# A hybrid attention layer on eight cores: norm weights as one row, and a new order of the first tiles and of one exchange

**Trace summary.** One profiled execution on the slowest core, in us unless ns is written; L12 is line 12 of the kernel. 1 busy time (PEld: TensorE's weight loads), 2 busy tenths in 40 slices (PEclk: granted clock), 3 DMA queues, 4 the chain that ended last, 5 costly groups with the idle time before them and its releaser, 6 DMA issues.

```text
span 681.8 us, 11427 instructions; the slowest of 8 cores (678.2 to 681.8 us)
## 1 busy us (share of the span) xinstructions
PE 659.1 (97%) x4504; PEld 625.2 (92%) x4504; DVE 505.8 (74%) x724; ACT 392.8 (58%) x608; POOL 90.7 (13%) x94
## 2 busy tenths in 40 slices
PE   3999999999999999999999999999999999999995
PEld 2999989999999999999999999999998777788884
DVE  4878887666756776576577567665797899998975
ACT  5664744554545546355555545454566886787762
POOL 2220010042014101400510141033000000000000
PEclk9999999999999999999999999999999999999998
DMA  8842223013202300230151033113459899999991
GB/s 255 284 147 73 62 63 117 9 32 111 107 1 80 108 32 19 75 124 2 40 147 33 1 83 104 32 32 84 162 165 343 274 315 321 323 306 319 328 300 63
DMA packets 41270, 93.38 MB, mean 137 GB/s; under 512 B 4720, under 2 KB 18032, under 8 KB 39680
## 3 DMA queue, kind: packets, MB, share of 16 engines
q1 hardware_dynamic: 41120, 92.56, 43.5%
q10 hardware_dynamic: 96, 0.09, 0.0%
HBM read 87.85 MB, written 0.52 MB: 130 GB/s over the span
## 4 chain that ended last, share of the span: by engine, by line
PE 73%; issue 19%; DMA 2%; DVE 2%; ACT 1%; POOL 1%; SPq 0%; POOLq 0%; ACTq 0%; DVEq 0%
PE banks L592 9%; PE banks L591 9%; PE banks L593 9%; PE banks L571 8%; PE banks L570 8%; PE banks L572 8%; PE banks L649 3%; PE banks L672 2%; PE banks L631 2%; PE banks L630 2%; PE banks L543 1%; PE banks L544 1%; PE banks L545 1%; DMA w_raw<-in_w_units 1%; PE banks L667 1%
## 5 line engine op out<-in xcount | busy, mean ns | idle before, releaser
L591 PE MATMUL banks<-w_lo,hn_hi 128*128 128x256 f32 (+1 forms) x520 | 147.5, 284 | 0.0
L592 PE MATMUL banks<-w_hi,hn_lo 128*128 128x256 f32 (+1 forms) x520 | 147.0, 283 | 0.0
L593 PE MATMUL banks<-w_hi,hn_hi 128*128 128x256 f32 (+1 forms) x520 | 146.9, 283 | 0.0
L570 PE MATMUL banks<-hn_hi,w_lo 128*128 128x344 f32 (+1 forms) x384 | 124.9, 325 | 0.0
L571 PE MATMUL banks<-hn_lo,w_hi 128*128 128x344 f32 (+1 forms) x384 | 123.2, 321 | 0.0
L572 PE MATMUL banks<-hn_hi,w_hi 128*128 128x344 f32 (+1 forms) x384 | 122.9, 320 | 0.0
L593 PEld LDWEIGHTS banks<-w_hi,hn_hi 128*128 128x128 f32 (+1 forms) x520 | 97.6, 188 | 0.5
L592 PEld LDWEIGHTS banks<-w_hi,hn_lo 128*128 128x128 f32 (+1 forms) x520 | 97.3, 187 | 0.4
L591 PEld LDWEIGHTS banks<-w_lo,hn_hi 128*128 128x128 f32 (+1 forms) x520 | 97.3, 187 | 0.5
L1042 DVE TENSOR_TENSOR w_lo<-w_raw,w_hi 128x1024 fp32r<-128x1024 f32 x56 | 69.4, 1241 | 6.7 <-ACT w_hi L725 6.4
L570 PEld LDWEIGHTS banks<-hn_hi,w_lo 128*128 128x128 f32 x384 | 72.3, 188 | 0.0
(11 more groups left out here) (240 smaller groups left out, 1444.3 us busy)
## 6 DMA issues: line engine op xcount, KB each, us to landing
hn_raw<-in_w_rows SPq DMA_DIRECT2D x31, 1024.0 KB, 12.3
w_raw<-in_w_units SPq DMA_DIRECT2D x58, 512.0 KB, 5.1
f_raw<-in_w_rows SPq DMA_DIRECT2D x10, 1024.0 KB, 12.7
att<-in_x SPq DMA_DIRECT2D x6, 512.0 KB, 11.6
rope<-rope SPq DMA_DIRECT2D x62, 43.0 KB, 1.9
first_raw<-in_w_rows SPq DMA_DIRECT2D x2, 1024.0 KB, 8.7
rope<-in_w_units SPq DMA_DIRECT2D x3, 512.0 KB, 5.0
mask<-in_w_units SPq DMA_DIRECT2D x3, 512.0 KB, 7.6
```

The costliest lines, as they stand in the source:

```text
L570: pe.matmul(out, lo(slot, k, P), x_hi, start=(k == 0), stop=False)
L591: pe.matmul(out, x_hi, lo(slot, k % 4, 2 * P), start=(k == 0), stop=False)
L592: pe.matmul(out, x_lo, hi(slot, k % 4, 2 * P), start=False, stop=False)
L593: mm = pe.matmul(out, x_hi, hi(slot, k % 4, 2 * P), start=False, stop=(k == KT - 1))
```

**Starting point.**

| what | before |
|---|---|
| profiled execution, time | 683.65 us |
| its span on the slowest core | 681.8 us |
| spans of the eight cores | 678.2 to 681.8 us |
| TensorE busy | 659.1 us (97%) |
| VectorE busy | 505.8 us (74%) |
| ScalarE busy | 392.8 us (58%) |
| GpSimd busy | 90.7 us (13%) |
| granted TensorE clock, eight cores | 0.996 to 0.997 of full |
| first meta tile: issue to landing | 1.17 us to 6.14 us |
| norm weights spread over 128 rows: 512 KB | issued at 1.63 us, 6.3 us to landing |
| first exchange of unit 1: the DMA part | from 88.95 us for 3.77 us |
| GpSimd's sine product behind it | from 92.86 us for 1.24 us |
| VectorE's cosine product of the same size | from 92.75 us for 0.53 us |

**Reference program.**

```python
def rmsnorm(x, g):
    y = xf * lax.rsqrt(jnp.mean(xf * xf, axis=-1, keepdims=True) + EPS)
    return (y * g.astype(jnp.float32)).astype(x.dtype)
...
hn = rmsnorm(h, norm_mix_g[layer])
proj = hn @ w_in[layer]
qa, ka, va, qb, kb, vb, ga, gb = jnp.split(proj, split_idx, axis=-1)
qa = rope(...); ka = rope(...)
oa, ob = differential attention, stick-breaking attention     # block by block
oa = rmsnorm(oa, subln_g[layer]) * (1.0 - lam_init)
merged = jax.nn.sigmoid(ga) * (oa @ w_out_a) + jax.nn.sigmoid(gb) * (ob @ w_out_b)
h = h + merged @ w_out
hm = rmsnorm(h, norm_mlp_g[layer])
h = h + jnp.square(jax.nn.relu(hm @ w_up)) @ w_down
return rmsnorm(h, norm_final_g)[:, N_META:]
```

**Patch.** The norm weights come as one row of 1,024 (4 KB) on ScalarE's queue, in place of 128 rows on SyncE's; TensorE multiplies it by a row of ones into two banks, and VectorE copies these into the tile that holds the weights. The meta tile's load goes ahead of the first full tile's. ScalarE's and VectorE's splits of slots 0 and 1 move, as do tile 2's square and tile 1's turn, which now stands between the two halves of the meta tile's value product. In unit 1, the first exchange is issued one slot load earlier, GpSimd's first sine product moves to VectorE, and two of VectorE's low parts move behind the rotation.

```diff
--- before.py
+++ after.py
@@ -60,7 +60,8 @@
 GATE_RAW = RAW + 2
 EARLY = 4
 LOADS_BEHIND = {1: (0, 1), 3: (2,), 5: (3,)}
-SPLITS_BEHIND = {0: (0, 1), 2: (2,), 3: (3,)}
+SPLITS_BEHIND = {2: (2,), 3: (3,)}
+GAIN_AT = 32
 FIRST_ORDER = (4, 5, 2, 3, 0, 1)
 SLOT_BEHIND = {6: 2, 7: 3, 8: 0, 9: 1}
 FIRST_SLOTS = {i: n for n, i in enumerate(FIRST_ORDER)}
@@ -283,6 +284,7 @@
 
 
     x_loaded, g_loaded, squared = s.sems("x_loaded", KEY_TILES + 1), s.sem("g_loaded"), s.sem("squared")
+    row_ones, gain_spread, gain_copied = s.sem("row_ones"), s.sem("gain_spread"), s.sem("gain_copied")
     mean_eps, rooted = s.sem("mean_eps"), s.sem("rooted")
     scaled, n_turned = s.sem("scaled"), s.sem("n_turned")
     n_hi_done, n_lo_done = s.sem("n_hi_done"), s.sem("n_lo_done")
@@ -313,12 +315,13 @@
     gate_done, gate_copied = s.sem("gate_done"), s.sem("gate_copied")
 
     S_BANKS, T_BANK, O_BANK = (4, 5, 6), 3, 7
+    GAIN_BANKS = (3, 2)
     N_BANKS = ((6, 7), (4, 5))
     norm_tiles = ["meta"] + list(range(SEQ // P - 1)) + ["q", SEQ // P - 1]
 
     x_bufs = [mask[:, 0:D], att[:, 0, 0:D], att[:, 1, 0:D], att[:, 2, 0:D], att[:, 3, 0:D], outs[:, 0, :], outs[:, 1, :],
               att[:, 0, 0:D], att[:, 1, 0:D], att[:, 4, 0:D]]
-    gain = x_rows[:, :]
+    gain, gain_row, ones_row = x_rows[:, :], mask[GAIN_AT:GAIN_AT + 1, 0:D], o_part[GAIN_AT:GAIN_AT + 1, 0, :]
     junk = s.sb("junk", [P, D])
     meta_stack = s.sb("meta_stack", [P, KT, LOW_AT + META], F32R)
     meta_low, meta_sum = junk[0:META, 4 * P:6 * P], junk[0:META, 6 * P:8 * P]
@@ -432,9 +435,8 @@
                 sp.wait_ge(w_lo_done, n + 1 - (GATE_RAW if n >= FIRST_GATE + RAW else RAW))
             sp.dma_start(raw(n)[0], a["w_units"][FIRST_ORDER[n] if n < UNIT_SLOTS else n]).then_inc(raw(n)[1], 16)
 
+        load_x(0)
         load_x(1)
-        load_x(0)
-        sp.dma_start(gain, a["norm_mix_g"]).then_inc(g_loaded, 16)
         for n in range(1, len(norm_tiles)):
             if n >= 7 and n < 9:
                 sp.wait_ge(n_turned, 2 * (n - 6) + 2)
@@ -472,9 +474,13 @@
             if u == 3:
                 sp.wait_ge(scaled, len(norm_tiles))
                 sp.dma_start(x_rows[:, :], a["x_rows"]).then_inc(rows.x_loaded, 16)
-            for n in range(first + 3, first + 6):
+            for n in range(first + 3, first + 5):
                 load_w(n)
-            swap(u, 0)
+            if u == 1:
+                swap(u, 0)
+            load_w(first + 5)
+            if u > 1:
+                swap(u, 0)
             load_w(first + 6)
             swap(u, 1)
             swap(u, 2)
@@ -672,10 +678,14 @@
                     mm = pe.matmul(out, val, at[:, ring, :, q], start=(t == 0), stop=(t == KEY_TILES - 1))
             mm.then_inc(valued, 1)
 
+        pe.wait_ge(row_ones, 1)
+        pe.wait_ge(g_loaded, 16)
+        for half in range(2):
+            pe.matmul(ps[:, GAIN_BANKS[half], :], ones_row, gain_row[:, half * BANK:(half + 1) * BANK], start=True, stop=True).then_inc(gain_spread, 1)
+
         pe.wait_ge(ident_made, 1)
 
         turn_tokens(0)
-        turn_tokens(1)
 
         items = iter(ITEMS + [None])
         item = next(items)
@@ -687,6 +697,8 @@
                     part(u, p, half)
                 elif half:
                     gate_slot(p)
+                if u == 0 and half == 0 and p == P_V:
+                    turn_tokens(1)
                 if u == 0 and half and p in TURN_BEHIND:
                     turn_tokens(TURN_BEHIND[p])
                 while item is not None and item[:2] == (u, (p, half)):
@@ -870,13 +882,18 @@
             act.wait_ge(o_summed, u + 1)
             act.activation(o_part[:, 0, :], outs[:, 0, u * P:(u + 1) * P], ACT.Square, accum_out=o_ssum[:, u:u + 1]).then_inc(o_squared, 1)
 
+        act.dma_start(gain_row, a["norm_mix_g"]).then_inc(g_loaded, 16)
         square(0)
         square(1)
+        split(0)
         for n in range(len(norm_tiles)):
+            if n == 1:
+                split(1)
+                square(2)
             tokens_high(n)
             for slot in SPLITS_BEHIND.get(n, ()):
                 split(slot)
-            if n + 2 < len(norm_tiles):
+            if 0 < n < len(norm_tiles) - 2:
                 square(n + 2)
             if 2 <= n <= 4:
                 values_high(0, n - 2)
@@ -1201,12 +1218,21 @@
             take(dve, u, "B1")
             values_low(u, 8)
 
+        dve.memset(o_part[:, 0, :], 1.0).then_inc(row_ones, 1)
         dve.memset(ones[:, :], 1.0).then_inc(zeroed, 1)
         dve.memset(words(v[:, 0, :, :, :].rearrange("p h x c -> p (h x c)")), 0.0).then_inc(zeroed, 1)
         dve.memset(minus_half[:, :], -0.5).then_inc(zeroed, 1)
         dve.memset(words(meta_stack[:, :, :].rearrange("p k c -> p (k c)")), 0.0).then_inc(zeroed, 1)
-        dve.wait_ge(g_loaded, 16)
-        for n in range(len(norm_tiles)):
+        for half in range(2):
+            dve.wait_ge(gain_spread, half + 1)
+            dve.tensor_copy(gain[:, half * BANK:(half + 1) * BANK], ps[:, GAIN_BANKS[half], :]).then_inc(gain_copied, 1)
+        dve.wait_ge(gain_copied, 2)
+        scale(0)
+        split(0)
+        tokens_low(0)
+        scale(1)
+        split(1)
+        for n in range(2, len(norm_tiles)):
             scale(n)
             if n:
                 tokens_low(n - 1)
@@ -1276,12 +1302,13 @@
         rotate_queries(dve, 1)
         take(dve, 0, "B1")
         split(slot_no(1, S_V))
+        turned_low(0, "B0", 0)
         times_cos(1, 0)
+        times_sin(dve, 1, 0)
         add_sin(1, 0)
-        turned_low(0, "B0", 0)
+        turned_low(1, "q", 0)
         split(slot_no(1, S_V + 1))
         keys_a_low(1, 0)
-        turned_low(1, "q", 0)
         times_cos(1, 1)
         add_sin(1, 1)
         turned_low(0, "B0", 1)
@@ -1395,8 +1422,8 @@
         pool.wait_ge(tables, 3 * 16)
         for c in range(2):
             times_sin(pool, 0, c)
-        pool.wait_ge(q_tables, 2 * 16)
-        for c in range(len(K_CHUNKS)):
+        pool.wait_ge(ka_added, 4)
+        for c in range(1, len(K_CHUNKS)):
             times_sin(pool, 1, c)
         take(pool, 1, "B0")
         for u in range(2, UNITS):
@@ -1880,7 +1907,7 @@
     cos, sin = rope_tables()
     x = np.ascontiguousarray(get["x"][0])
     shared = {
-        "x": x, "meta_tokens": get["meta_tokens"], "norm_mix_g": np.broadcast_to(get["norm_mix_g"].reshape(1, D), (P, D)),
+        "x": x, "meta_tokens": get["meta_tokens"], "norm_mix_g": get["norm_mix_g"].reshape(1, D),
         "w_units": unit_slots(get["w_in"][0]),
         "w_rows": row_slots(*(get[k][0] for k in ("w_out_a", "w_out_b", "w_out", "w_up", "w_down"))),
         "cos_k": cos, "sin_k": sin,
```

**Predicted.** TensorE, busy for 97% of the span, was taken to bound the kernel. Gains of 1.5 us (start) and 0.7 us (exchange), less 0.2 us, made 2.0 us from some 684 us: 682.0 us, between 679.4 and 684.8 us.

**Effect.** Change in run time: +0.37%.

The changed kernel took 686.48 us (median of 11 runs), the kernel before 684.74 us; the ratio is 1.0037, with a 95% interval of 1.0027 to 1.0047; by the ratio it is about 2.5 us slower. In the profiled execution the eight spans went from 678.2-681.8 us to 679.0-684.3 us.

What follows compares the result with a forecast made beforehand.

Steps and rivals of the forecast that it cites:

- an earlier start: Head of the kernel: scaling and first value product begin earlier; 1.0 to 2.0 us of gain, 1.5 us likely.
- the exchange in unit 1: First exchange of unit 1: earlier issue and sine product on VectorE remove TensorE waits; counted as 0.7 us of gain.
- 0.2 us given back: From 60 to 80 us, VectorE busy 19.29 of 20 us: part of an early start may be lost, 0.2 us.
- the landing of the norm row: Start of the kernel: the row of norm weights was estimated to land near 3.5 us.
- its spread over 128 rows: Start, on TensorE: 512 columns cost at least 1.0 us, perhaps twice that; 2 to 4 us for both halves.
- the two copies behind it: Start: two copies of the spread weights out of the banks add about 1.3 us.
- the first scaling: Start: the meta tile's scaling begins near 7.3 us, 1.1 us earlier than before.
- the first value product: Start, on TensorE: begins near 10.7 us, 2.7 us earlier, with no turn of tile 1 ahead of it.
- the 1.4 us of waits: TensorE's waits around unit 1's first exchange: the most that earlier issue and sine product on VectorE can remove.
- The waits of 0.8 and 0.6 us: TensorE's two waits around the first exchange of unit 1, taken as what counts besides when its queue starts.
- The strongest way to the other side: Start: the spread lands late, TensorE and VectorE held behind it, start back by 2 us: 686 us; no separate chance given.
- released by the root and not by the norm weights: Kernel before, at the start: the meta tile's scaling, beginning at 8.42 us, was read as waiting for its root.

**Why the prediction was wrong.**

The prediction was 682.0 us, 2 us faster than before: 1.5 us from an earlier start, 0.7 us from the exchange in unit 1, less 0.2 us given back. The kernel took 686.48 us, 2.5 us slower.

**Main cause.** The loss comes from the exchange part, which was counted as a gain of 0.7 us. VectorE's new order there, put alone into the kernel before, took it from 684.24 to 686.72 us, a ratio of 1.0036 (1.0023 to 1.0049); the exchange ahead of the slot load, alone, gave 1.0022 (1.0007 to 1.0038). The start alone gave 0.9970 (0.9958 to 0.9981). With all three it is 1.0037, and the changed kernel with only the slot load put back ahead of the exchange has 1.0006: VectorE's order costs what the start gains, and the late load makes the rest.

**The start: the gain was real, its steps right in part and by luck.** The prediction put the landing of the norm row near 3.5 us (measured 2.8 us), its spread over 128 rows by TensorE at 2 to 4 us (3.75 us), the two copies behind it at 1.3 us in sum (0.69 us each, the first during the spread), and the first scaling near 7.3 us. By those terms it would have been 6.8 to 8.8 us. It began at 7.34 us, since an early row and a first copy that ran during the spread made up for a spread near the upper end, and that it fell on 7.3 us is luck. It put the first value product near 10.7 us, as the end of the chain behind this scaling. That was 12.54 us on the slowest core and 10.2 to 11.5 us on the others, and it was set by something that the chain leaves out: on seven of eight cores it came 2.63 or 2.64 us after ScalarE's start on the first weight slot, which had landed at 7.6 to 9.9 us. The gain was put at 1.5 us; with the start changed alone the kernel took 682.27 us against 684.24 us, 2.0 us less. At the first product the median core led by 2.8 us; behind it now stands the turn of tile 1 (1.1 to 1.9 us), and when unit 1's keys began the changed kernel led by 1.3 us and the one with only the start changed by 1.4 us.

**The exchange: wrong, and the step that failed.** "The earlier issue and the sine product on VectorE can at most remove the 1.4 us of waits" took two things for granted. First, that an issue placed earlier in SyncE's queue happens earlier. The exchange needs ScalarE's copy of the keys and left 0.5 us after its start in both kernels; what really moved was the load of a 512 KB weight slot, from 81.12 us to 88.85 us (the slowest core of each kernel). On the slowest core it landed 3.25 us too late for ScalarE, which held the high parts of keys and queries behind its split. Second, it asked only what VectorE's list gains, and not who waits for the parts that move back: the low part of the turned attention weights went ahead of the rotation of the keys, and that of the queries ahead of the keys' low part. The keys' low part is what others wait for. The low part of unit 1's first keys ended at 98.93 us in the kernel with only the new order; ScalarE's copy of the third key chunk needs the buffer that it reads and waited 3.03 us; TensorE then waited 1.4, 0.5 and 0.4 us on each of eight cores. From the start of unit 1's keys to that of unit 2's, on the median of eight cores, the new order lost 2.06 us; with the keys' low part put back ahead of the queries' it lost 1.00 us, and with that of the turned attention weights put back behind the rotation 1.47 us. What the sine product on VectorE costs by itself was not measured.

**What there was to gain: read on one core only.** The waits of 0.8 and 0.6 us were those of the slowest core. The same list for the other cores before has 0.9 and 0.7 us on core 0, a single 0.2 us on four cores and nothing on two. On cores 0 and 3 GpSimd's sine product began 5.9 and 5.7 us after SyncE's issue of the exchange, on the other six 3.8 to 3.9 us after it, and VectorE waited; what made those two exchanges slower was not found. These two cores also had the longest spans (681.0 and 681.8 us, the next 680.2 us), so in that execution there was something to gain; but it does not stay in place. With only the start changed, and the exchange issued and multiplied as before, one core had a slow exchange (5.0 us) and TensorE waited there 0.2 us at most on any core. The new order stalls all eight.

**The share given back: not there.** The prediction took off 0.2 us, as VectorE is nearly full from 60 to 80 us. With the start changed alone, the median core's lead was 1.34 us at 31 us, 1.44 us at 85 us and 1.64 us at 149 us; TensorE does not wait in that stretch.

**The strongest way to the other side** was named as a late spread, with 686 us. The time was about that, for another reason; the spread did hold the first scaling by 2.3 us behind the inverse root on the slowest core, and the start still won. The prediction read this scaling as released by the root and not by the norm weights; in the kernel before that holds on the slowest core and two more, and on the other five the norm weights came last.

The Trainium skill, in the page Perfetto Trace Analysis, section Tensor Engine Instruction (MATMUL, LD_WEIGHTS), says that the execution queues of ScalarE and VectorE are strictly first in, first out. The traces agree: ScalarE sat for 3.25 us on the split of a slot not yet landed, while the rotated keys behind it had been ready since 94.29 us.

**What to carry to other kernels.**

An issue moved ahead in a queue is no earlier if it waits for data; what moves for certain is the one that it passes. So for each moved piece ask what it passes, and which other engine frees a buffer or a copy by it. Read a wait on all cores before you price its removal, and time the parts of a mixed change apart: here one of them was worth 0.3% and was hidden by the others.

**What was not expected of the hardware.**

The cosine product of 352 columns took VectorE 1.26 us when GpSimd's sine product ran beside it, and 0.52 us in the kernel with only VectorE's new order, where GpSimd was idle; the sine product took GpSimd 2.01 us in the kernel before beside VectorE's work, and 1.23 us on core 3. There VectorE's product had begun 0.11 us ahead of GpSimd's and took 0.53 us, though GpSimd's ran beside it; on the six cores where the cosine product took 1.26 us GpSimd's had begun 1.1 us ahead. The kernel before, core 6, VectorE and then GpSimd:

```profile
90.97 1.26 DVE L1047 TENSOR_TENSOR rope<-rope,tables 128x352 f32<-128x352 f32 x1
```

```profile
89.83 2.01 POOL L404 TENSOR_TENSOR rope<-rope,tables 128x352 f32<-128x352 f32 x1 [42.12 <-DMA rope<-rope]
```

And core 3, VectorE and then GpSimd:

```profile
92.75 0.53 DVE L1047 TENSOR_TENSOR rope<-rope,tables 128x352 f32<-128x352 f32 x1 [0.53 <-DMA rope<-rope]
```

```profile
92.86 1.23 POOL L404 TENSOR_TENSOR rope<-rope,tables 128x352 f32<-128x352 f32 x1 [43.89 <-DMA rope<-rope]
```

On core 6 VectorE's product ends 0.39 us behind GpSimd's (92.23 and 91.84 us), so, at 0.52 us alone, most of it seems to have run after the other was done. So where GpSimd was first, the cosine product cost VectorE 1.26 us, more than both products do on VectorE alone, 0.52 us each. The Trainium skill, in the page SBUF — State Buffer, section SBUF: two separate sides, says that a VectorE instruction with two inputs in SBUF and a GpSimd instruction that reads it take turns at a port pair for their whole length. These lengths agree with that; no run here isolates it.
